# Delta inverse: block transposes on VectorE in place of turns on TensorE, masks made ahead on GpSimd

## The chip, the cores and the metric

One Trainium2 chip, one of its cores. The metric is the device time of one execution in microseconds (us). The engines are TensorE (PE; PEld is its weight load), VectorE (DVE), ScalarE (ACT), GpSimd (POOL) and SyncE (SP). Each takes its instructions in the order in which the program wrote them, and they wait for each other by semaphores.

## What is computed

A model of three layers on 272 tokens of width 1024: a gated delta network with its feed-forward, a short convolution with its feed-forward, and a third block with attention and a Fourier mix. The change touches one step of the first, the chunked delta rule:

```
m = where(strict, einsum("bhnid,bhnjd->bhnij", k_beta, k) * decay, 0.0)
a_mat = eye(CHUNK) + m
u = triangular_solve(a_mat, v_beta, left_side=True, lower=True)
w = triangular_solve(a_mat, k_beta * exp(g)[..., None], left_side=True, lower=True)
```

The kernel doesn't solve; it forms the inverse of each triangular matrix.

## The kernel before, in words

The tokens are handled as 17 blocks of 128 rows: two for each of 8 heads, and one (MB) that holds the 16 meta tokens of all heads. They are worked on in five groups: groups 0 to 3 have four blocks, group 4 has the meta block alone.

`bn` holds the matrix m of each block, negated and laid out transposed; `gu` holds the inverse as it grows. The two 64-row halves of a block (LOW, HIGH) are inverted side by side. It starts with pairs (`first_inverse`, level 0). Then each level doubles the size of the inverted diagonal blocks: with D the inverse so far and L the coupling block below the diagonal, it needs D times L times D. So for a step (l, g), level l of group g, there are

- `x_mm` (L1987): X = bn times the turned inverse, 4 blocks x 2 halves x 64x64 matmuls, 8 matmuls in the program, each of which shows as two in the trace;
- `mask_x` (L1223) on DVE: copies X from PSUM to `ex` and keeps only the coupling block of this level, by a multiplication with a constant mask;
- `y_mm` (L2007): Y = ex times the inverse;
- `add_y` (L1233) on DVE: the inverse in `gu` grows by Y;
- `turn` (L2029) on PE: transposes the new inverse by a matmul with the identity, as `x_mm` of the next level wants it; `turned` (L614) on ACT copies it from PSUM to `gt`.

Level 6 (TOP) couples LOW with HIGH: here `turn` is a transpose of the LOW half (L2026), X and Y are L1984 and L2004, ACT's `unfold` copies the HIGH half beside, and POOL clears a corner (L501). Group 4 is finished after level 3.

The order is written out by hand. The list STEPS has 32 steps (l, g), beginning with the gates of groups 0 to 3 (level 0) and going up the levels with the groups in turn. All engines walk along it. At step j, PE issues `y_mm` of step j-2, the turns of step j-3 (and of level 0 of step j-2), then `x_mm` of step j; DVE does `add_y` of step j-2, the first inverse of step j-1, `mask_x` of step j. Other work is tied to steps:

- at level-0 steps the gates (decay matrices): ACT exponentials and copies, DVE `gate_diff` and `gate_products` (L1186, L1201, L1203), POOL's two products with the decay (L488, L491), and weight units on PE between them;
- at ten steps `turn_rows` (L1970), transposes of four blocks of keys or values on PE, which ACT copies (L644);
- at steps 13 to 27 eleven parts of the rotary angles on DVE (L1071 to L1097, 18 instructions on 32 rows), and at 16, 18 and 21 a weight split (L415);
- at step 24 `meta_v0`, whose values POOL spreads over the heads (L494), and at step 27 `meta_s0` on PE (L2045), which waits for that; at step 29 `meta_o0`.

After the list come `ks_mm` (L2063, state products), the last `y_mm`, and a weight unit.

DVE's part of a step:

```
if step_at(j - 2)[0]:
    add_y(step_at(j - 2))
...
if step_at(j - 1)[0] == 0:
    first_inverse(step_at(j - 1)[1])
if l == 0:
    gate_products(g)
elif l:
    mask_x((l, g))
```

Of the kernel before, what the change touches and what calls it, by code (L numbers as in the profile page):

```python
# [15 lines left out]
P = 128  # L16
# [31 lines left out]
AFTER_GATES = 5  # L48
# [22 lines left out]
TURNS = [m for j in range(len(STEPS) + 3) for m in turns_of(j)]  # L71
TURN_AT = {m: i for i, m in enumerate(TURNS)}
ONE_BANK_TURNS = sum(len(turns_of(j)) for j in range(AFTER_GATES))


# [91 lines left out]
def build(nc, io):  # L167
    ctx = ExitStack()
    with ctx:
# [217 lines left out]
        def turn_bank(i):  # L387

            return ps[7] if i >= ONE_BANK_TURNS and (i - ONE_BANK_TURNS) % 2 == 0 else ps[3]

# [91 lines left out]
        def _(pool):  # L482


            for g, i in OPENS_AT.items():
                b0, n = GROUPS[g]
                pool.wait_ge(kq_read, i + 1)
# [4 lines left out]

            pool.wait_ge(v0_read, 1)
# [25 lines left out]
        def _(act):  # L519
# [85 lines left out]
            def turned(m):  # L605

                l, g = m
                b0, n = GROUPS[g]
                i = TURN_AT[m]
                if l == 0:  # L610
                    act.wait_ge(qg_ready, OPENS_AT[g] + 1)
                act.wait_ge(mm_turn, i + 1)
                part = LOW if l == TOP - 1 else slice(0, P)
                nc.scalar.activation(gt[part, b0:b0 + n, LOW], halves_at(turn_bank(i), n, part), ACT.Copy).then_inc(tu_ready, 1)  # L614
# [417 lines left out]
        def _(dve):  # L1032
# [203 lines left out]
            for j in range(len(STEPS) + 2):  # L1236
# [13 lines left out]
                elif l:  # L1250
                    mask_x((l, g))
# [1356 lines left out]
```

## Time and profile before

| | |
|---|---|
| median of 3 runs | 1286.99 us (1286.51 to 1289.04) |
| the profiled execution | 1286.66 us, its span 1284.7 us |
| mean granted TensorE clock, of full speed | 0.998 |
| busy: PE, PEld, DVE, ACT, POOL | 98%, 94%, 77%, 53%, 4% |

The span is the time from the first to the last instruction. Times within the trace count from its start. A matmul's end is modelled, since matmuls overlap in the engine, so how fast PE works is read from the distance of the starts. "Idle before" names what an engine waited for last.

### The profile page before, as it was taken

What the parts mean: (1) busy time and instruction counts of PE and PEld (TensorE: products, weight loads), DVE (VectorE), ACT (ScalarE), POOL (GpSimd) and SP (SyncE); (2) the same over time, 40 slices, a digit from 0 to 9 for tenths busy, and PEclk for the clock granted to TensorE, in tenths of its full rate; (3) what the DMA queues carried; (4) which work ended last, traced back from release to release, by engine and by line L of the source; (5) the groups of instructions that cost most, each with busy time, mean ns of one, the idle gap of its engine ahead of it and who ended that gap; (6) DMA issues with size and microseconds to landing.
All of it is one profiled execution on the core that took longest, in us unless ns stands there. A gap on an engine that the chain in (4) does not pass through costs nothing.

```text
span 1284.7 us, 29083 instructions
## 1 busy us (share of the span) xinstructions
PE 1255.6 (98%) x10579; PEld 1208.9 (94%) x10579; DVE 994.9 (77%) x1818; ACT 685.4 (53%) x1117; POOL 54.7 (4%) x93
## 2 busy tenths in 40 slices
PE   9999999999999999999999999999999999999997
PEld 8998898999999999999998899998899999999986
DVE  6897749998878898998877787775566768877654
ACT  6866445655543544665554565554365566655541
POOL 0012000000001000000000000000000000000000
PEclk9999999999999999999999999999999999999999
DMA  7541123688888588388875366665455336666651
GB/s 270 155 125 35 52 83 116 224 292 269 289 284 287 190 301 285 115 309 270 280 249 169 99 204 186 183 199 192 136 173 189 119 112 183 195 180 184 225 179 34
DMA packets 64778, 244.74 MB, mean 191 GB/s; under 512 B 7200, under 2 KB 8512, under 8 KB 64704
## 3 DMA queue, kind: packets, MB, share of 16 engines
q1 hardware_dynamic: 54048, 204.77, 48.8%
q0 software_dynamic: 10656, 38.93, 9.7%
q8 instruction: 52, 0.85, 0.3%
q14 instruction: 22, 0.18, 0.0%
HBM read 242.63 MB, written 1.05 MB: 190 GB/s over the span
## 4 chain that ended last, share of the span: by engine, by line
PE 79%; DVE 3%; ACT 1%; issue 1%; DVEq 0%; ACTq 0%
PE ps L1805 18%; PE ps L1804 18%; PE ps L1806 18%; PE ps L2170 10%; PE ps L2171 5%; PE ps L1819 1%; PE ps L1825 1%; PE ps L1820 1%; PE ps L2315 1%; PE ps L2317 1%; PE ps L2316 1%; DVE wlo L415 1%; PE ps L2426 1%; PE ps L2220 0%; DVE xb L1447 0%
## 5 line engine op out<-in xcount | busy, mean ns | idle before, releaser
L1804 PE MATMUL ps<-hhi,whi 128*128 128x258 f32 (+4 forms) x1952 | 557.4, 286 | 2.7 <-DVE hlo L1052 1.6
L408 ACT ACTIVATE whi<-raw 128x1024 fp32r<-128x1024 f32 (+1 forms) x360 | 400.3, 1113 | 292.7 <-PE ps L1806 169.9
L1805 PE MATMUL ps<-hlo,whi 128*128 128x258 f32 (+4 forms) x1952 | 555.5, 285 | 0.0
L1806 PE MATMUL ps<-hhi,wlo 128*128 128x258 f32 (+4 forms) x1952 | 550.1, 282 | 0.0
L415 DVE TENSOR_TENSOR wlo<-raw,whi 128x1024 fp32r<-128x1024 f32 (+1 forms) x360 | 463.5, 1293 | 86.4 <-ACT whi L408 81.8
L1804 PEld LDWEIGHTS ps<-hhi,whi 128*128 128x128 f32 x1952 | 369.9, 190 | 5.2 <-DVE wlo L415 4.2
L1806 PEld LDWEIGHTS ps<-hhi,wlo 128*128 128x128 f32 x1952 | 371.3, 190 | 0.0
L1805 PEld LDWEIGHTS ps<-hlo,whi 128*128 128x128 f32 x1952 | 369.9, 189 | 0.3
L2170 PE MATMUL ps<-aboth,whi 128*128 128x512 f32 x528 | 185.3, 395 | 0.0
L2171 PE MATMUL ps<-aboth,wlo 128*128 128x256 f32 x528 | 147.9, 280 | 0.0
L2170 PEld LDWEIGHTS ps<-aboth,whi 128*128 128x128 f32 x528 | 99.1, 188 | 22.9
L2171 PEld LDWEIGHTS ps<-aboth,wlo 128*128 128x128 f32 x528 | 99.4, 188 | 0.0
L1322 DVE SCALAR_TENSOR_TENSOR ring<-ring,cb 128x1024 f32<-128x1024 f32 x72 | 87.6, 1218 | 0.2 <-DMA ring<-in_ada_w 0.2
L1804 PE MATMUL ps<-aboth,whi 128*128 128x260 f32 (+1 forms) x240 | 68.2, 284 | 0.3 <-DVE aboth L1535 0.3
L1806 PE MATMUL ps<-aboth,wlo 128*128 128x260 f32 (+1 forms) x240 | 67.9, 283 | 0.0
L1805 PE MATMUL ps<-aboth,whi 128*128 128x260 f32 (+1 forms) x240 | 67.6, 282 | 0.0
L512 POOL DMA_DIRECT2D ring<-in_ada_w x70 | 36.9, 528 | 385.7 <-DVE ring L1322 385.7
L748 ACT ACTIVATE tb<-ps,vec 128x260 f32<-128x260 f32 (+1 forms) x44 | 20.9, 474 | 51.3 <-PE ps L1806 51.1
L1804 PEld LDWEIGHTS ps<-aboth,whi 128*128 128x128 f32 x240 | 45.2, 188 | 0.6 <-DVE aboth L1535 0.5
L1806 PEld LDWEIGHTS ps<-aboth,wlo 128*128 128x128 f32 x240 | 45.2, 188 | 0.0
L1805 PEld LDWEIGHTS ps<-aboth,whi 128*128 128x128 f32 x240 | 45.2, 188 | 0.1
L1819 PE MATMUL ps<-hhi,whi 128*128 128x258 f32 (+3 forms) x160 | 40.4, 291 | 4.5 <-ACT hhi L811 2.7
(419 smaller groups left out, 1554.0 us busy)
## 6 DMA issues: line engine op xcount, KB each, us to landing
raw<-in_w_up SPq DMA_DIRECT2D x176, 512.0 KB, 4.1
raw<-in_w_down SPq DMA_DIRECT2D x64, 704.0 KB, 4.2
ring<-in_ada_w POOLq DMA_DIRECT2D x72, 512.0 KB, 5.0
raw<-in_w_mix SPq DMA_DIRECT2D x48, 512.0 KB, 3.5
raw<-in_w_a_in SPq DMA_DIRECT2D x32, 512.0 KB, 3.6
raw<-in_w_b_cx SPq DMA_DIRECT2D x16, 512.0 KB, 4.9
raw<-in_w_a_out SPq DMA_DIRECT2D x8, 512.0 KB, 3.6
raw<-in_w_b_gate SPq DMA_DIRECT2D x8, 512.0 KB, 4.4
```

The lines of the kernel that those rows point to most:

```text
L408: nc.scalar.activation(whi[:, s, 0:blocks * P], raw[:, s, 0:blocks * P], ACT.Copy).then_inc(hi_split, 1)
L415: nc.vector.tensor_tensor(wlo[:, s, 0:blocks * P], raw[:, s, 0:blocks * P], whi[:, s, 0:blocks * P], ALU.subtract).then_inc(lo_split, 1)
L512: pool.dma_start(ring[:, o, :], io["ada_w"][i * 2 + o]).then_inc(ld_ada[o], 16)
L748: nc.scalar.activation(tb[:, p, 0:n], ps[s0][:, 0:n], ACT.Copy, scale=col(j * 3 + taps)).then_inc(f_tap, 1)
L1322: nc.vector.scalar_tensor_tensor(ring[:, r, :], ring[:, r, :], 1.0, cb[:], ALU.mult, ALU.mult, accum_out=small[:, bass.ds(o + 440, 1)]).th ...
L1804: nc.tensor.matmul(out, whi[:, s, w], rhi(k0 + k), start=first and k == 0, stop=False)
L1805: nc.tensor.matmul(out, whi[:, s, w], rlo(k0 + k), start=False, stop=False)
L1806: ins = nc.tensor.matmul(out, wlo[:, s, w], rhi(k0 + k), start=False, stop=last and k == blocks - 1)
L1819: nc.tensor.matmul(ps[s][:, 0:n], whi[:, s, w], hhi[:, k, 0:n], start=k == 0, stop=False)
L1820: nc.tensor.matmul(ps[s][:, 0:n], wlo[:, s, w], hhi[:, k, 0:n], start=False, stop=False)
L2170: nc.tensor.matmul(both, whi[:, s, w], aboth[:, :, h0 + k, 0:SEQ], start=s % 2 == 0 and k == 0, stop=False)
L2171: ins = nc.tensor.matmul(both[:, 0:SEQ], wlo[:, s, w], ahi[:, h0 + k, 0:SEQ], start=False, stop=end)
```

## The change

- The turns of levels 0 to 4 leave PE, and their copies leave ACT. After `first_inverse` and after `add_y`, DVE transposes `gu` in blocks of 32x32 (`turn_blocks`), into the HIGH columns of `gu`, which lie unused until the top level. Up to level 5 the inverse consists of diagonal blocks of at most 32x32, so that this is the transpose that `x_mm` wants. The turns of level 5 stay (4 of them).
- The mask is applied to `bn` instead of to X, for levels 2 to 5. POOL does this (`mask_level`), in two instructions of 64 rows for each (l, g), in the order of the steps, each after the one before. It comes after the gate products of groups 0 to 3; those of group 4 follow (2, 1), and L494 comes after all 36. `x_mm` waits for its mask.
- For levels 2 to 6 ACT copies X to `ex` (`copy_x`); level 1 keeps DVE's `mask_x`.

```diff
-    late = [step_at(j - 3)] if step_at(j - 3)[0] else []
-    first = [step_at(j - 2)] if step_at(j - 2)[0] == 0 else []
-    return [(l, g) for l, g in late + first if (l + 1, g) in MERGE_AT]
+    l, g = step_at(j - 3)
+    return [g] if l == TOP - 1 else []
+BLOCK_TURNS = [(l, g) for j in range(len(STEPS) + 2) for l, g in
+               ([step_at(j - 2)] if step_at(j - 2)[0] else []) + ([step_at(j - 1)] if step_at(j - 1)[0] == 0 else [])
+               if l < TOP - 1 and (l + 1, g) in MERGE_AT]
+BLOCK_TURN_AT = {m: i for i, m in enumerate(BLOCK_TURNS)}
+MASKS = [(l, g) for l, g in MERGE_AT if 1 < l < TOP]
+MASK_AT = {m: i for i, m in enumerate(MASKS)}
...
+        def masked(l, half, b0, n):
+            tile, side = {2: (ex, HIGH), 3: (gt, HIGH), 4: (gt, LOW), 5: (ex, HIGH)}[l]
+            return tile[half, b0:b0 + n, side]
...
-            for g, i in OPENS_AT.items():
+            def open_group(g):
                 b0, n = GROUPS[g]
+                i = OPENS_AT[g]
                 pool.wait_ge(kq_read, i + 1)
                 nc.gpsimd.tensor_tensor(ca[:, b0:b0 + n, :], ca[:, b0:b0 + n, :], ex[:, b0:b0 + n, :], ALU.mult).then_inc(ca_ready, 1)
                 pool.wait_ge(d_exp, 2 * i + 2)
                 q_ = blocks_at(1, b0, n)
                 nc.gpsimd.tensor_tensor(q_, q_, gt[:, b0:b0 + n, :].rearrange("p b t -> p (b t)"), ALU.mult).then_inc(qg_ready, 1)
+            def mask_level(m):
+                l, g = m
+                b0, n = GROUPS[g]
+                if l == 2:
+                    pool.wait_ge(m_ready, OPENS_AT[g] + 1)
+                    pool.wait_ge(qg_ready, max(OPENS_AT[g] + 1, WIDE_GATES))
+                if l == TOP - 1:
+                    pool.wait_ge(mm_x, MERGE_AT[2, g] + 1)
+                for i, half in enumerate(HALVES):
+                    if MASK_AT[m] or i:
+                        pool.wait_ge(l_masked, 2 * MASK_AT[m] + i)
+                    nc.gpsimd.tensor_tensor(masked(l, half, b0, n), bn[half, b0:b0 + n, half],
+                                            bcast(cm[half, C_LEVEL + l, HIGH], n), ALU.mult).then_inc(l_masked, 1)
+            for g in range(WIDE_GATES):
+                open_group(g)
+            for m in MASKS:
+                if m == (2, 2):
+                    pool.wait_ge(l_masked, 2 * MASK_AT[m])
+                    open_group(WIDE_GATES)
+                    pool.wait_ge(qg_ready, WIDE_GATES + 1)
+                mask_level(m)
+            pool.wait_ge(l_masked, 2 * len(MASKS))
             pool.wait_ge(v0_read, 1)
...
-                nc.scalar.activation(gt[part, b0:b0 + n, LOW], halves_at(turn_bank(i), n, part), ACT.Copy).then_inc(tu_ready, 1)
+                nc.scalar.activation(gt[LOW, b0:b0 + n, LOW], halves_at(turn_bank(i), n, LOW), ACT.Copy).then_inc(tu_ready, 1)
+            def copy_x(m):
+                (l, g), j = m, MERGE_AT[m]
+                b0, n = GROUPS[g]
+                part, sign = (HIGH, -1.0) if l == TOP else (slice(0, P), 1.0)
+                act.wait_ge(mm_x, j + 1)
+                nc.scalar.activation(ex[part, b0:b0 + n, LOW], halves_at(ps[j % 2], n, part), ACT.Copy, scale=sign).then_inc(x_copied, 1)
...
-                for m in turns_of(j):
-                    turned(m)
-                    if m[0] == TOP - 1:
-                        unfold(m[1])
+                for t in turns_of(j):
+                    turned(t)
+                if STEPS[j] in COPIES_AT:
+                    copy_x(STEPS[j])
+                for t in turns_of(j):
+                    unfold(t)
...
+                dve.wait_ge(gu0_ready, OPENS_AT[g] + 1)
+                turn_blocks(g)
+            def turn_blocks(g):
+                b0, n = GROUPS[g]
+                nc.vector.transpose(gu[:, b0:b0 + n, HIGH], gu[:, b0:b0 + n, LOW]).then_inc(block_turned, 1)
             def mask_x(m):
                 (l, g), j = m, MERGE_AT[m]
                 b0, n = GROUPS[g]
                 dve.wait_ge(mm_x, j + 1)
-                if l == 1:
-                    dve.wait_ge(ca_ready, OPENS_AT[g] + 1)
-                if l == TOP:
-                    nc.vector.tensor_scalar(ex[HIGH, b0:b0 + n, LOW], halves_at(ps[j % 2], n, HIGH), -1.0, None, ALU.mult).then_inc(x_ready, 1)
-                else:
-                    nc.vector.tensor_tensor(ex[:, b0:b0 + n, LOW], halves_at(ps[j % 2], n),
-                                            bcast(cm[:, C_LEVEL + l, LOW], n), ALU.mult).then_inc(x_ready, 1)
+                dve.wait_ge(ca_ready, OPENS_AT[g] + 1)
+                nc.vector.tensor_tensor(ex[:, b0:b0 + n, LOW], halves_at(ps[j % 2], n),
+                                        bcast(cm[:, C_LEVEL + l, LOW], n), ALU.mult).then_inc(x_masked, 1)
...
+                if m in BLOCK_TURN_AT:
+                    dve.wait_ge(gu_ready, j + 1)
+                    turn_blocks(g)
...
-                elif l:
+                elif l == 1:
...
+            def x_taken(m):
+                if m[0] == 1:
+                    pe.wait_ge(x_masked, FIRST_AT[m] + 1)
+                else:
+                    pe.wait_ge(x_copied, COPIES_AT[m] + 1)
             def x_mm(m):
                 (l, g), j = m, MERGE_AT[m]
                 b0, n = GROUPS[g]
-                pe.wait_ge(tu_ready, TURN_AT[l - 1, g] + 1)
+                if l == TOP:
+                    pe.wait_ge(tu_ready, TURN_AT[g] + 1)
+                else:
+                    pe.wait_ge(block_turned, BLOCK_TURN_AT[l - 1, g] + 1)
+                if m in MASK_AT:
+                    pe.wait_ge(l_masked, 2 * MASK_AT[m] + 2)
                 if j > 1:
-                    pe.wait_ge(x_ready, j - 1)
+                    x_taken(MERGES[j - 2])
                 else:
                     pe.wait_ge(tiles_read, SLOTS + U_Z + j + 1)
                 for b in range(b0, b0 + n):
                     to = slice((b - b0) * HALF, (b - b0 + 1) * HALF)
                     if l == TOP:
                         last = nc.tensor.matmul(ps[j % 2][HIGH, to], bn[LOW, b, HIGH], gt[LOW, b, LOW], start=True, stop=True)
-                    else:
-                        for half in HALVES:
-                            last = nc.tensor.matmul(ps[j % 2][half, to], bn[half, b, half], gt[half, b, LOW], start=True, stop=True)
+                        continue
+                    for half in HALVES:
+                        low_left = masked(l, half, b, 1)[:, 0, :] if m in MASK_AT else bn[half, b, half]
+                        last = nc.tensor.matmul(ps[j % 2][half, to], low_left, gu[half, b, HIGH], start=True, stop=True)
                 last.then_inc(mm_x, 1)
...
-                    for half in HALVES:
-                        last = nc.tensor.matmul(turn_bank(i)[half, to], gu[half, b, LOW], ident[half, half], start=True, stop=True)
...
-        out.append(-1.0 * ((i >> (l + 1) == j >> (l + 1)) & (i >> l & 1 == 1) & (j >> l & 1 == 0)))
+        level = -1.0 * ((i >> (l + 1) == j >> (l + 1)) & (i >> l & 1 == 1) & (j >> l & 1 == 0))
+        if l > 1:
+            level[:, HALF:] = np.tile(level[0:HALF, 0:HALF].T, (2, 1))
+        out.append(level)
```

## Rows read from the trace of the kernel before

**Rows 1.** The page: span, busy time by engine, the chain that ended last.

```profile
span 1284.7 us, 29083 instructions
...
PE 1255.6 (98%) x10579; PEld 1208.9 (94%) x10579; DVE 994.9 (77%) x1818; ACT 685.4 (53%) x1117; POOL 54.7 (4%) x93
...
PE 79%; DVE 3%; ACT 1%; issue 1%; DVEq 0%; ACTq 0%
```

**Rows 2.** By windows: stretch, length, busy us (instructions) per engine, clock, DMA share, GB/s.

```profile
100.00:140.00 40.00, 38.70 (x864) 35.55 (x864) 30.74 (x74) 23.29 (x70) 7.08 (x6) 1.00 0.19 55
```

**Rows 3.** Groups by shape, 95 to 165 us: busy us, mean ns, idle before, releaser.

```profile
L2029 PE MATMUL ps<-cm,gu 64*64 64x64 f32 x332 | 13.9, 221 | 1.2 <-DVE gu L1212 0.8 <-DVE gu L1233 0.4
...
L415 DVE TENSOR_TENSOR wlo<-raw,whi 128x1024 fp32r<-128x1024 f32 x7 | 9.0, 1292 | 1.0 <-ACT whi L408 1.0
L1223 DVE TENSOR_TENSOR ex<-ps,cm 128x256 f32<-128x256 f32 x20 | 8.4, 422 | 5.1 <-PE ps L1987 4.8
...
L614 ACT ACTIVATE gt<-ps 128x256 f32<-128x256 f32 x20 | 7.7, 384 | 8.0 <-PE ps L2029 8.0
```

**Rows 4.** Timeline, one cycle of the stage: start, duration, engine, line.

```profile
118.12 0.42 PEld L1970 LDWEIGHTS ps<-cm,kvq 128*128 128x128 f32 x4
...
118.23 0.42 DVE L1223 TENSOR_TENSOR ex<-ps,cm 128x256 f32<-128x256 f32 x1
...
118.70 0.55 PEld L2007 LDWEIGHTS ps<-gu,ex 64*64 64x64 f32 x16 [0.17 <-DVE ex L1223]
...
119.16 0.55 PEld L2029 LDWEIGHTS ps<-cm,gu 64*64 64x64 f32 x16
...
119.63 0.55 PEld L1987 LDWEIGHTS ps<-gt,bn 64*64 64x64 f32 x16
...
119.90 0.38 ACT L614 ACTIVATE gt<-ps 128x256 f32<-128x256 f32 x1
```

**Rows 5.** Timeline, landmarks from the mask of (1,2) to the last Y.

```profile
116.32 0.42 DVE L1223 TENSOR_TENSOR ex<-ps,cm 128x256 f32<-128x256 f32 x1
...
147.41 0.54 PEld L1987 LDWEIGHTS ps<-gt,bn 64*64 64x64 f32 x16
...
148.02 0.30 PEld L2045 LDWEIGHTS ps<-rr,ktm 128*128 128x128 f32 x2
...
152.06 0.42 DVE L1233 TENSOR_TENSOR gu<-gu,ps 128x256 f32<-128x256 f32 x1
...
157.88 0.54 PEld L2004 LDWEIGHTS ps<-gu,ex 64*64 64x64 f32 x8
```

**Rows 6.** Timeline of POOL, 102 to 146 us.

```profile
102.49 2.26 POOL L491 TENSOR_TENSOR kvq<-kvq,gt 128x512 f32<-128x512 f32 x1
107.57 1.29 POOL L488 TENSOR_TENSOR ca<-ca,ex 128x512 f32<-128x512 f32 x1 [2.82 <-ACT ca L634]
108.82 1.45 POOL L491 TENSOR_TENSOR kvq<-kvq,gt 128x512 f32<-128x512 f32 x1
...
115.13 0.45 POOL L491 TENSOR_TENSOR kvqm<-kvqm,gt 128x128 f32<-128x128 f32 x1
144.06 1.90 POOL L494 TENSOR_TENSOR rr<-vn,vec 128x1024 f32<-128x1024 f32 x1 [28.47 <-ACT vn L662]
```

**Rows 7.** Timeline of DVE: beside POOL and without it.

```profile
98.78 0.85 DVE L1210 TENSOR_TENSOR gu<-bn,cm 64x256 f32<-64x256 f32 x2
...
106.42 1.13 DVE L1201 SCALAR_TENSOR_TENSOR bn<-ps,small,ex 128x128 f32<-128x128 f32 x4 [0.50 <-PE ps L1956]
...
108.31 2.24 DVE L1210 TENSOR_TENSOR gu<-bn,cm 64x256 f32<-64x256 f32 x2
...
136.94 0.29 DVE L1071 TENSOR_SCALAR sb<-tb 32x256 f32<-32x256 f32 x1
...
144.45 0.43 DVE L1223 TENSOR_TENSOR ex<-ps,cm 128x256 f32<-128x256 f32 x1 [0.44 <-PE ps L1987]
144.91 1.20 DVE L1071 TENSOR_SCALAR sb<-ab 32x256 f32<-32x256 f32 x1
```

More of the change, by code:

```diff
@@ L47 @@
 WIDE_GATES = 4
-AFTER_GATES = 5
 ROWS_AT = {7: 0, 9: 1, 11: 2, 13: 3, 14: 4, 16: 5, 18: 6, 19: 7, 22: 8, 24: 9}
@@ L64, in turns_of @@
 def turns_of(j):
-    late = [step_at(j - 3)] if step_at(j - 3)[0] else []
-    first = [step_at(j - 2)] if step_at(j - 2)[0] == 0 else []
-    return [(l, g) for l, g in late + first if (l + 1, g) in MERGE_AT]
-TURNS = [m for j in range(len(STEPS) + 3) for m in turns_of(j)]
-TURN_AT = {m: i for i, m in enumerate(TURNS)}
-ONE_BANK_TURNS = sum(len(turns_of(j)) for j in range(AFTER_GATES))
+    l, g = step_at(j - 3)
+    return [g] if l == TOP - 1 else []
+TURNS = [g for j in range(len(STEPS) + 3) for g in turns_of(j)]
+TURN_AT = {g: i for i, g in enumerate(TURNS)}
+BLOCK_TURNS = [(l, g) for j in range(len(STEPS) + 2) for l, g in
+               ([step_at(j - 2)] if step_at(j - 2)[0] else []) + ([step_at(j - 1)] if step_at(j - 1)[0] == 0 else [])
+               if l < TOP - 1 and (l + 1, g) in MERGE_AT]
+BLOCK_TURN_AT = {m: i for i, m in enumerate(BLOCK_TURNS)}
+MERGES = [m for m in STEPS if m[0] > 0]
+FIRST_AT = {m: i for i, m in enumerate(m for m in MERGES if m[0] == 1)}
+COPIES_AT = {m: i for i, m in enumerate(m for m in MERGE_AT if m[0] > 1)}
+MASKS = [(l, g) for l, g in MERGE_AT if 1 < l < TOP]
+MASK_AT = {m: i for i, m in enumerate(MASKS)}
 N_A = 262
@@ L387, in turn_bank @@
         def turn_bank(i):
-            return ps[7] if i >= ONE_BANK_TURNS and (i - ONE_BANK_TURNS) % 2 == 0 else ps[3]
+            return ps[7] if i % 2 else ps[3]
+        def masked(l, half, b0, n):
+            tile, side = {2: (ex, HIGH), 3: (gt, HIGH), 4: (gt, LOW), 5: (ex, HIGH)}[l]
+            return tile[half, b0:b0 + n, side]
         def halves_at(bank, n, part=slice(0, P)):
@@ L1992, in y_mm @@
                 b0, n = GROUPS[g]
-                pe.wait_ge(x_ready, j + 1)
+                x_taken(m)
                 if j == 0:
@@ L2008, in y_mm, with turn @@
                 last.then_inc(mm_y, 1)
-            def turn(m):
-                (l, g), i = m, TURN_AT[m]
+            def turn(g):
+                i = TURN_AT[g]
                 b0, n = GROUPS[g]
-                if l == 0:
-                    pe.wait_ge(gu0_ready, OPENS_AT[g] + 1)
-                else:
-                    pe.wait_ge(gu_ready, MERGE_AT[m] + 1)
-                if i == ONE_BANK_TURNS:
+                pe.wait_ge(gu_ready, MERGE_AT[TOP - 1, g] + 1)
+                if i < 2:
                     pe.wait_ge(m_ready, WIDE_GATES)
                     pe.wait_ge(kq_read, WIDE_GATES)
-                free = i if i < ONE_BANK_TURNS else i - 1
-                if free > 0:
-                    pe.wait_ge(tu_ready, free)
+                else:
+                    pe.wait_ge(tu_ready, i - 1)
                 for b in range(b0, b0 + n):
                     to = slice((b - b0) * HALF, (b - b0 + 1) * HALF)
-                    if l == TOP - 1:
-                        last = nc.tensor.transpose(turn_bank(i)[LOW, to], gu[LOW, b, LOW], ident[LOW, LOW])
-                        continue
-                    for half in HALVES:
-                        last = nc.tensor.matmul(turn_bank(i)[half, to], gu[half, b, LOW], ident[half, half], start=True, stop=True)
+                    last = nc.tensor.transpose(turn_bank(i)[LOW, to], gu[LOW, b, LOW], ident[LOW, LOW])
                 last.then_inc(mm_turn, 1)
@@ L2071, in _ @@
                     y_mm(step_at(j - 2))
-                for m in turns_of(j):
-                    turn(m)
+                for t in turns_of(j):
+                    turn(t)
                 if l == 0:
```

11 lines of the change are left out of this document (4 added, 7 removed).

## The prediction

> **What bounds the kernel now.** I read the page first. TensorE (PE) is busy for 98% of the span, and the chain that ended last is PE for 79% of it [rows 1]: time that PE gains or loses in a stage reaches the end, as long as nothing else becomes the last to be ready. The table by windows shows the stage of the change: the delta inverse runs from the gates (about 85 us) to 158 us, from 100 to 140 us DMA is busy 19%, and VectorE (DVE) is the second busiest engine with 30.7 of 40 us [rows 2]. So weights aren't the limit here, and nothing behind the stage is changed: what is won or lost in it is passed on.
>
> The groups by shape give the prices [rows 3], the timeline of one cycle shows the chain [rows 4]. PE issues a batch of 16 small matmuls every 0.47 us (119.16, 119.63). The engine that reads a batch starts 0.74 us after the batch began (119.16 to 119.90), and PE goes on about 0.05 us after a reader ends (118.23 plus 0.42, then 118.70). PE is dense here, but only just: DVE waits for it, and in places it for DVE.
>
> The landmarks [rows 5]: DVE masks the first product of (1,2) at 116.32; PE issues X of (5,3) at 147.41 and the meta state (L2045) at 148.02; DVE adds Y of (5,3) at 152.06; the last Y batch starts at 157.88 and ends 0.54 later, at 158.4.
>
> **The change, part by part.**
>
> *Turns leave PE.* 332 matmuls go [rows 3]: 20 batches of 16 and 3 of 4, 20 x 0.47 + 3 x 0.12 = 9.8 us of PE time. This is the most that the change can give, if PE stayed the limit.
>
> *ScalarE.* 23 turn copies of 0.38 us go, 22 copies of first products of the same shapes come. I cost this at nothing: the copy has the place of DVE's mask in the chain, and ScalarE stood idle for 8.0 us before the turn copies [rows 3], so it isn't full. Without that cover each copy would cost its 0.38. In the top level ScalarE has one operation more per group, which I count below.
>
> *DVE.* 22 masks go, of 0.42 us (two are smaller); 23 block transposes come. The trace has no transpose. The nearest rows are masks of the same 128x256 shape, 0.42 us [rows 3]; from below stands 0.29, a one-operand instruction from SBUF with 256 columns [rows 7]; from above 0.84, two passes. I take the mask's, 0.45 with the step to the next instruction. DVE's total is then even, but not its place: four transposes fall among the gates, where DVE has no mask to give up. By the Trainium skill, "VectorE: DVE Perf Modes", section on the three transpose paths, a 128x128 bf16 block transpose takes 311 ns; with 128 more columns at its clock of 0.96 GHz that is an estimate of 0.44 us, and the sum would be some 0.3 us higher by it.
>
> *GpSimd (POOL).* 18 masks in two halves, 32 of 64x256 and 4 of 64x64, enter a queue that stood idle for 28.47 us [rows 6]. Price: 128x512 took 1.29 us and 128x128 took 0.45, so 2.2 ns a column and 0.17 fixed: 0.73 for 256 columns, 0.31 for 64. Bounds: 0.48 (1024 columns took 1.90) and 1.29 (strided halves as dear as the whole block). Each half waits for the one before it; I add 0.07: 0.80 and 0.38. Queued behind: the gates of group 4 and the meta product L494 (1.90 us), for which PE's meta state waits.
>
> *The lock between DVE and POOL.* This decides. L1071 took 0.29 us alone and 1.20 beside L494, ending 0.15 after it; two L1210 took 0.85 together, and 2.24 beside POOL's masking of group 3; L491 took 2.26 beside a weight split, where its shape takes 1.29 [rows 6, 7]. They exclude each other when DVE has two SBUF operands, or one in a fast form. An instruction with one operand from PSUM kept its 0.43 beside L494 (144.45) [rows 7]. The transpose has one SBUF operand; I take it as free, like the mask, and if it is not, each loses 0.3. The Trainium skill, "SBUF — State Buffer", section on who interferes with whom, says that the loser blocks until the other's whole instruction is over. The row is milder: the last L1210 ended at 110.55, 0.28 after POOL (108.82 plus 1.45), with part of its 0.42 hidden. By that rule as it stands the sum would be about 2 us worse.
>
> **The sum.**
>
> *Entry, up to the mask of (1,2).* DVE is nearly full among the gates: 0.50 us of waiting at 106.42 [rows 7]. Three transposes cost 3 x 0.45 - 0.5 = +0.85 there. PE's three saved turns are of no use, since Y of (1,0) waits for DVE. POOL then starts its level-2 masks just when DVE forms the first inverse of group 3; DVE is blocked there now too, so I add only 0.15. Group 4's gates move by this 1.0 us, and by the transpose of (1,0), of which I count half: 0.2. Its three small first-inverse instructions meet POOL's masks of (2,2) and (2,3) at 0.5 us each, +1.5; the transposes of (1,1) and (0,4) stand before the mask too, partly in idle time: +0.3. Together **+3.0**: 116.3 becomes 119.3.
>
> *From the mask of (1,2) to the add of (5,3).* Now 35.7 us (116.32 to 152.06). DVE's work after the change: 17 adds and 14 transposes at 0.45 (13.95), 5 small ones (1.3), 3 masks (1.15), 3 weight splits of 1.22 (3.75 with gaps), 18 rotary-angle instructions (11 of 0.29, 7 of 0.42, 6.6 with gaps): 26.75. Under the lock, while POOL is busy, come 3 splits and about 11 of the angle instructions. Ten of these 14 find POOL at work 8 times in 10 with half of 0.65 us left: 0.26 each. Four directly follow another one, and POOL takes the lock in between: 0.5 each. Together +4.6. DVE waits for PE in steps 9 to 12 (PE 4.6 us with two row turns of 0.58 [rows 4], DVE 3.9: 0.7), and at the end, where X of (5,3), the meta state (1.9) and three batches lie between DVE's last transpose and the last add (1.7). Sum 33.75, so **-2.0**. PE needs 19 steps x 0.94 + ten row turns, less small groups: about 21.5 us. It is no longer the limit, and that is where the 9.8 us go.
>
> *POOL in the same stretch.* Group 4's product ends at 116.9 (now 115.13 plus 0.45, moved by 1.3); 28 x 0.80 + 4 x 0.38 = 23.9; 5.5 us of DVE's work in between: 146.3; L494 to 148.2. X of (5,3) comes 4.1 us before the add, at 148.9: L494 is 0.7 us early.
>
> *Top level.* Now 6.4 us from the add of (5,3) to 158.4. The chain alone (add, turn, copy, X, copy, 2 us of state products, Y) is 4.7; with ScalarE's third operation per group I count **-1.0**.
>
> Total: +3.0 - 2.0 - 1.0 = 0. The profiled execution took 1286.66 us (its span of 1284.7 and 1.96 around it), so **1286.7 us**; the median shown, 1286.99, is 0.3 above that execution. About 0.2%, 2.6 us, is what a measurement of this kernel can tell from no change.
>
> **Rivals.**
>
> 1. *The lock costs little* (DVE's second instruction gets in before POOL, or POOL is done before the angles start). The 4.6 us and some 2 us of the entry go: 1280.1. For it: PE does give up 9.8 us. Against it: every meeting of the two in [rows 6, 7] shows a wait. A transpose of 0.29 would give 18 x 0.16 = 2.9, a lock half as dear 3.3. Chance of all that ends faster by over 0.2%: 0.28.
>
> 2. *POOL becomes the limit.* From a half-mask of 0.825 us on (0.7 spare over 28 of them), L494 is ready after X of (5,3), and PE stands before the meta state with the rest of the last two levels behind it: 2.8 us for each 0.1 us. At 1.0 us the end is +4.9, 1291.6; at 1.29 it is +13. For it: 36 masks stand in one queue ahead of L494, and no row has strided halves with a wait between. Against it: the spare POOL time, 28.47 us, covers my price. Chance 0.22 for over 2.6 us.
>
> 3. *The transpose is dear.* At 0.84, 18 of them add 18 x 0.42 = 7.6 us: 1294.3. If they fall under the lock, 14 x 0.3 = 4.2: 1290.9. Chance 0.10.
>
> **How the numbers follow.** No difference has 0.40; faster 0.28; slower 0.32 (rivals 2 and 3). The forecast's own range is 1284.1 to 1289.3. For 8 in 10 the range takes in rival 1 (down to 1280.0), and rivals 2 and 3 up to 1294.0; it leaves out masks near their upper bound, and two gains at once.
>
> **What the profile after would show.** L2029 is gone. PE's idle time before X and Y batches is clearly up, released by DVE. Transposes take about 0.42 and do not stretch beside POOL; angle instructions take 0.5 to 1.0. POOL is busy almost without a break from 117 to 146, half-masks near 0.73, and L494 ends at 148; the last Y ends near 158.4. I would be wrong if transposes stretch, if L2045 waits for POOL, or if DVE keeps its durations beside the masks: in that last case the end comes some 6 us earlier.

## The result, and the profile after

The changed kernel takes 1290.37 us (median of 21 runs, 1288.11 to 1292.28), the kernel before 1287.29 in the same sessions: a ratio of 1.0024, interval 1.0018 to 1.0030. It is 3.1 us slower. The prediction was no difference, 1286.7 us. 1290.4 lies outside the forecast's own range (1284.1 to 1289.3) and inside the wider one, which took in the rivals (1280.0 to 1294.0).

The page of the changed kernel: span and busy time by engine.

```profile
span 1288.7 us, 28439 instructions
...
PE 1248.4 (97%) x10247; PEld 1201.4 (93%) x10247; DVE 1000.7 (78%) x1819; ACT 685.4 (53%) x1116; POOL 81.1 (6%) x129
```

Against [rows 1], TensorE (PE) has 332 matmuls and 7.2 us less and GpSimd (POOL) 26.4 us more; VectorE (DVE) has 5.8 us more, though its instructions are one more in all. The groups by shape, 95 to 165 us, answer to [rows 3]: busy us, mean ns, idle before, releaser.

```profile
L2071 PE MATMUL ps<-gu,ex 64*64 64x64 f32 x332 | 15.2, 231 | 11.0 <-DVE gu L1281 5.6 <-DVE ex L1271 4.9 <-ACT ex L657 0.5
L519 POOL TENSOR_TENSOR ex<-bn,cm 64x256 f32<-64x256 f32 x16 | 13.4, 836 | 1.8 <-POOL ex L519 0.3
...
L519 POOL TENSOR_TENSOR gt<-bn,cm 64x256 f32<-64x256 f32 x16 | 12.5, 782 | 1.3
L1264 DVE STREAM_TRANSPOSE gu<-gu 128x256 f32<-128x256 f32 x20 | 8.9, 445 | 0.7
L1281 DVE TENSOR_TENSOR gu<-gu,ps 128x256 f32<-128x256 f32 x20 | 8.3, 418 | 6.7 <-PE ps L2071 6.4
L427 DVE TENSOR_TENSOR wlo<-raw,whi 128x1024 fp32r<-128x1024 f32 x5 | 7.5, 1505 | 0.0
L657 ACT ACTIVATE ex<-ps 128x256 f32<-128x256 f32 x16 | 6.1, 383 | 11.1 <-PE ps L2051 11.1
```

PE now stands 11 us ahead of its Y batches (L2071), nearly all of it for DVE, which sets this stage now. The 20 wide transposes (L1264) take 445 ns in the mean and 447 at most. The splits (L427) went from 1.2 or 1.3 to 1.5 us.

To compare executions, whose start of the stage differs by up to 2 us, I measure **the inverse** from a gate instruction on DVE to the start of the last Y batch. The landmark, which the expectations below call the first gate instruction, is that of group 2; the gates of groups 0 and 1 lie ahead of it. In the kernel before, the gates of groups 0 and 2:

```profile
86.23 1.12 DVE L1186 SCALAR_TENSOR_TENSOR ex<-ps,small,never 128x128 f32<-128x128 f32 x4
...
96.61 1.12 DVE L1186 SCALAR_TENSOR_TENSOR ex<-ps,small,never 128x128 f32<-128x128 f32 x4
```

With the last Y at 157.88 [rows 5] that is 61.27 us. In the changed kernel's timeline, with the mask of (1,2) and the add of (5,3) between:

```profile
86.12 1.12 DVE L1231 SCALAR_TENSOR_TENSOR ex<-ps,small,never 128x128 f32<-128x128 f32 x4
...
96.97 1.12 DVE L1231 SCALAR_TENSOR_TENSOR ex<-ps,small,never 128x128 f32<-128x128 f32 x4
...
118.88 0.72 DVE L1271 TENSOR_TENSOR ex<-ps,cm 128x256 f32<-128x256 f32 x2
...
156.19 0.42 DVE L1281 TENSOR_TENSOR gu<-gu,ps 128x256 f32<-128x256 f32 x1 [0.82 <-PE ps L2071]
...
162.11 0.68 PE L2068 MATMUL ps<-gu,ex 64*64 64x64 f32 x8
```

That is 65.14 us, 3.9 more. It leaves out the first of the new transposes, which DVE does ahead of group 2's gate: from gate to gate it takes 10.85 us here and 10.38 before. Counted from group 0's gate the changed kernel needs 75.99 us in place of 71.65, 4.3 more; the span grew by 4.0. Behind the inverse nothing changed. Two things in this trace were in no term of the sum. The first is the end of the inverse:

```profile
148.34 1.90 POOL L533 TENSOR_TENSOR rr<-vn,vec 128x1024 f32<-128x1024 f32 x1 [4.40 <-ACT vn L705]
...
148.95 1.44 DVE L1116 TENSOR_SCALAR sb<-ab 32x256 f32<-32x256 f32 x1
150.42 0.42 DVE L1117 TENSOR_TENSOR ab<-ab,sb 32x256 f32<-32x256 f32 x1
150.87 0.75 DVE L1281 TENSOR_TENSOR gu<-gu,ps 128x256 f32<-128x256 f32 x2
151.35 0.41 PE L2085 MATMUL ps<-cm,gu 64*64 64x64 f32 x4 [1.59 <-DVE gu L1281]
151.69 0.68 PE L2051 MATMUL ps<-gu,ex 64*64 64x64 f32 x16
152.30 1.98 PE L2101 MATMUL ps<-rr,ktm 128*128 128x512 f32 x4
...
154.94 0.42 DVE L1281 TENSOR_TENSOR gu<-gu,ps 128x256 f32<-128x256 f32 x1 [2.80 <-PE ps L2071]
```

POOL's meta product rr (L533) had waited 4.40 us, not for its masks but for the meta value from ScalarE. Angle part 9 (L1116) meets it and takes 1.44 us, the add of (5,0) comes behind that, and PE stands 1.59 us for the add. X of (5,3) follows at 151.69 (147.41 before, [rows 5]).

The second is PE's clock. Windows of the changed kernel, then one of the kernel before (busy us per engine, granted clock, DMA share, GB/s):

```profile
112.00:118.00 6.00, 5.26 (x74) 4.55 (x74) 4.00 (x12) 1.60 (x7) 3.61 (x7) 0.72 0.01 3
...
142.00:148.00 6.00, 4.40 (x74) 3.84 (x72) 4.91 (x11) 1.88 (x7) 1.87 (x2) 0.72 0.27 91
```

```profile
142.00:148.00 6.00, 5.53 (x142) 4.95 (x140) 4.94 (x11) 2.53 (x9) 1.90 (x1) 1.00 0.10 37
```

In the kernel before the granted clock was 1.00 through the stage. In the changed kernel it is 0.72 in its two windows, and 0.50 (1.2 GHz) for part of each, after PE had stood still.

### The profile page after: what moved, and what is told of

Read it like the earlier page. It is cut to its first block, busy times and chain, and to the rows that moved or that the text cites. A ratio compares the mean times of both kernels' runs of the same rounds, so it can differ in the third digit from the quotient of the medians.

```text
span 1288.7 us, 28439 instructions
## 1 busy us (share of the span) xinstructions
PE 1248.4 (97%) x10247; PEld 1201.4 (93%) x10247; DVE 1000.7 (78%) x1819; ACT 685.4 (53%) x1116; POOL 81.1 (6%) x129
## 4 chain that ended last, share of the span: by engine, by line
PE 85%; DVE 10%; ACT 2%; issue 1%; DMA 1%; DVEq 0%; ACTq 0%; SPq 0%
PE ps L1855 19%; PE ps L1856 19%; PE ps L1857 18%; PE ps L2226 9%; PE ps L2227 5%; DVE wlo L427 3%; DVE tb L1150 2%; PE ps L1870 2%; PE ps L1876 2%; PE ps L1871 1%; DMA raw<-in_w_a_in 1%; PE ps L2371 1%; PE ps L2372 1%; PE ps L2373 1%; ACT whi L420 1%
## 5 line engine op out<-in xcount | busy, mean ns | idle before, releaser
L427 DVE TENSOR_TENSOR wlo<-raw,whi 128x1024 fp32r<-128x1024 f32 (+1 forms) x360 | 464.4, 1295 | 86.4 <-ACT whi L420 81.9
```

Source lines behind the costliest of these rows:

```text
L427: nc.vector.tensor_tensor(wlo[:, s, 0:blocks * P], raw[:, s, 0:blocks * P], whi[:, s, 0:blocks * P], ALU.subtract).then_inc(lo_split, 1)
```

## The experiments

All ran beside the kernel before. Times are medians; the inverse comes from each profile, first from group 2's gate, then from group 0's. The second is the one to compare kernels with and without DVE's transposes by.

| kernel | gate of group 2 | last Y | inverse | from group 0 | time | ratio to before |
|---|---|---|---|---|---|---|
| before | 96.61 | 157.88 | 61.27 | 71.65 | 1287.29 | 1 |
| before_again | 97.41 | 158.69 | 61.28 | 71.67 | 1287.42 (one run) | |
| after | 96.97 | 162.11 | 65.14 | 75.99 | 1290.37 | 1.0024 (1.0018 to 1.0030) |
| after_again_a | 96.89 | 162.78 | 65.89 | 76.73 | 1291.42 (one run) | |
| after_again_b | 97.44 | 160.70 | 63.26 | 74.10 | 1289.37 (one run) | |
| before_plus_masks | 97.02 | 161.99 | 64.97 | 75.35 | 1291.63 | 1.0029 (1.0017 to 1.0041) |
| no_masks | 96.65 | 155.64 | 58.99 | 69.83 | 1284.59 | 0.9978 (0.9969 to 0.9988) |
| late9 | 97.16 | 159.92 | 62.76 | 73.59 | 1288.16 | 1.0009 (1.0000 to 1.0018) |
| s0_only | 97.76 | 165.09 | 67.33 | 78.16 | 1291.34 | 1.0030 (1.0018 to 1.0042) |
| clock_fill | 97.28 | 160.54 | 63.26 | 74.10 | 1290.91 | 1.0023 (1.0013 to 1.0032) |
| fill_early | 97.33 | 161.75 | 64.42 | 75.26 | 1290.39 | 1.0023 (1.0013 to 1.0033) |
| fill_late | 96.76 | 160.04 | 63.28 | 74.12 | 1290.78 | 1.0024 (1.0015 to 1.0033) |
| late9_fill | 97.28 | 160.42 | 63.14 | 73.98 | 1289.30 | 1.0014 (1.0005 to 1.0023) |
| rope_later | 97.17 | 156.55 | 59.38 | 70.22 | 1284.70 | 0.9978 (0.9969 to 0.9987) |
| before_rope_later | 98.15 | 157.89 | 59.74 | 70.13 | 1286.48 | 0.9993 (0.9984 to 1.0002) |
| plus_masks_rope_later | 97.18 | 159.83 | 62.65 | 73.04 | 1289.12 | 1.0010 (1.0001 to 1.0019) |
| rope_later_fill | 97.21 | 156.71 | 59.50 | 70.34 | 1284.19 | 0.9973 (0.9964 to 0.9982) |
| rope_later_s0 | 97.46 | 154.88 | 57.42 | 68.25 | 1283.69 | 0.9968 (0.9957 to 0.9980) |
| before_rope_later_s0 | 97.27 | 156.99 | 59.72 | 70.11 | 1285.97 | 0.9990 (0.9981 to 0.9999) |
| turns0_pe | 96.36 | 153.46 | 57.10 | 67.48 | 1283.34 | 0.9967 (0.9956 to 0.9978) |

### The masks, taken away and alone

no_masks takes POOL's masks out of the changed kernel:

```
-MASKS = [(l, g) for l, g in MERGE_AT if 1 < l < TOP]
+MASKS = []
...
-low_left = masked(l, half, b, 1)[:, 0, :] if m in MASK_AT else bn[half, b, half]
+low_left = cm[half, C_PAIR, HIGH] if l > 1 else bn[half, b, half]
```

> The changed kernel without GpSimd's 36 half-masks: levels 2 to 5 multiply by a plane of zeros, so the coupling blocks of these levels are left out; GpSimd's last gate product follows the other four at once. Lock theory (VectorE's angle and split instructions are stretched by about 4.4 us beside GpSimd's masks, and that is what made the stage longer): the angle and split group loses about 4.4 us, the stretch from the mask of (1,2) to the add of (5,3) falls from 37.3 to about 33 us, and the kernel from 1290.4 to about 1286. Wait theory (VectorE now waits on a longer round of TensorE, ScalarE, TensorE for each merge, and time that VectorE saves becomes waiting): the stretch falls by at most 1.5 us, with VectorE's idle time ahead of L1281 up by 3 us or more; the kernel stays at 1289 or above.

before_plus_masks gives the kernel before POOL's new program, with `masked(...)` replaced by `ex[half, b0:b0 + n, HIGH]`.

> The kernel before with the changed kernel's 36 half-masks on GpSimd, in the same places, into the upper half of ex that nobody reads there. Nothing is taken off any other engine. Lock theory: VectorE's angles and splits are stretched as in the changed kernel, and the kernel takes 3.5 to 5 us more than before (about 1291). Wait theory: in the kernel before VectorE stands 10 us in the stage, takes up most of the stretching there, and the kernel is 1.5 us slower at most.

no_masks took 5.8 us off the changed kernel, before_plus_masks put 4.0 us (by its ratio 3.7) on the kernel before. Both signs speak for the lock theory; the wait theory wanted 1.5 us at most in each. In no_masks the gain is larger than the lock's 4.4 us (the stretch took 31.83 us in place of 37.31, and about 33 was expected), so something else went with the masks there. The groups of before_plus_masks, whose PE clock was 1.00 in the windows from 106 to 120 and from 140 to 162 us:

```profile
L511 POOL TENSOR_TENSOR ex<-bn,cm 64x256 f32<-64x256 f32 (+1 forms) x36 | 27.6, 766 | 3.4 <-POOL ex L511 0.5
...
L419 DVE TENSOR_TENSOR wlo<-raw,whi 128x1024 fp32r<-128x1024 f32 x5 | 6.6, 1322 | 0.0
L1115 DVE SCALAR_TENSOR_TENSOR tb<-ab,tb 32x256 f32<-32x256 f32 x3 | 2.3, 764 | 0.1
```

and those of no_masks, the same instruction of the angles:

```profile
L1128 DVE SCALAR_TENSOR_TENSOR tb<-ab,tb 32x256 f32<-32x256 f32 x3 | 1.3, 417 | 0.1
```

764 ns beside the masks, 417 without. In before_plus_masks the mask of (1,2) comes 21.10 us after the first gate instruction (19.71 before), the add of (5,3) 38.05 us later (35.74), the last Y 5.82 after that (5.82): 1.4 of the masks' price is at the entry, 2.3 in the stretch. (The entry is the part up to the mask of (1,2), the stretch that from there to the add of (5,3).)

### The angles, moved out

rope_later moves all angle parts behind the inverse:

```
-                if j in ROPE_AT:
...
-                    rope_angles(ROPE_AT[j])
...
+                    for part in range(6):
+                        rope_angles(part)
...
```

> The changed kernel with all eleven parts of the angle computation moved out of the inverse to VectorE's idle stretches behind it (parts 0 to 5 ahead of the first update of the state, 6 to 10 among the later splits). They take 10.6 us of VectorE in the inverse. If VectorE's work sets the stage (lock theory and its sum), the stage falls by 6 us or more and the kernel to 1283 to 1286, as the idle stretches behind take the parts without delay. If the round of waits sets it, VectorE's idle time ahead of L1281 grows by what the angles leave, the stage falls by 2 us at most, and the kernel stays at 1288 or above.

before_rope_later is the kernel before with the same move.

> The kernel before with the same move of the eleven angle parts behind the inverse as in rope_later: the control for that run. There the parts run beside little of GpSimd's work and take 7.2 us. If VectorE's work sets the stage in the kernel before as well, this falls by 3 to 6 us to 1282 to 1285 and is level with rope_later or ahead of it: then moving the angles and not the change made rope_later fast. If VectorE's waits in the kernel before (about 10 us in the stage) hide the angles, it stays within 1.5 us of 1287.6 and rope_later is ahead by the change.

plus_masks_rope_later is before_plus_masks with it.

> The kernel before with GpSimd's 36 half-masks and with the angles moved behind the inverse. Lock theory: only the three splits and the instructions of the gates still run from SBUF to SBUF beside the masks, so the masks, which cost 4.0 us with the angles in their place, now cost at most 2 us over before_rope_later (splits 1.59 to 1.67 us in place of 1.21, two of the three, and 1 us at the gates). Rival (the masks cost by something else than the instructions that VectorE runs beside them, as by memory traffic that slows every engine): they cost 3.5 us or more here too.

rope_later fell by 5.7 us, the control by 0.8 or 1.0. So DVE's work sets the stage in the changed kernel and not in the one before, where waits hide most of the angles. Without the angles the change is ahead by 1.8 us in the medians. The two profiles don't place this in the inverse, which takes 70.22 and 70.13 us from group 0's gate: 1.4 us of the lead lies ahead of that gate (86.33 against 87.76), and what it consists of stays open. In plus_masks_rope_later the masks still cost 2.6 us, between the two expectations: by the landmarks 1.4 us is the entry (21.08 against 19.68), which the lock's figure had as 1, and 1.5 the stretch (35.75 against 34.24). That falls short of the rival's 3.5, yet is 0.6 over the lock's bound. The trace has most of it. At the entry three instructions of the first inverses take 0.83, 0.88 and 0.76 us beside the masks, in place of 0.43, 0.45 and 0.23. In the stretch the three splits take 4.56 us in place of 3.66; of the remaining 0.6, some 0.4 is a pause of PE inside a Y batch (ahead of 147.35) for which the trace names no wait. The rival is refuted by the instructions that read PSUM: the masks on DVE take 421 ns beside POOL and 423 without, the adds 420 both times.

rope_later showed the next limit, in its timeline:

```profile
144.79 1.90 POOL L533 TENSOR_TENSOR rr<-vn,vec 128x1024 f32<-128x1024 f32 x1
...
146.74 1.98 PE L2105 MATMUL ps<-rr,ktm 128*128 128x512 f32 x4 [1.25 <-POOL rr L533]
...
149.39 0.42 DVE L1281 TENSOR_TENSOR gu<-gu,ps 128x256 f32<-128x256 f32 x1 [4.63 <-PE ps L2075]
```

rr now follows the last mask with no wait of its own, and PE stands for it ahead of the meta state: POOL is the limit, the prediction's second rival, one move later.

### The end of the inverse

late9 moves the last two angle parts alone:

```
-ROPE_AT = {..., 24: 8, 25: 9, 27: 10}
+ROPE_AT = {..., 24: 8, 28: 9, 29: 10}
```

> The changed kernel with the last two angle parts alone moved, from steps 25 and 27 to steps 28 and 29. In the changed kernel part 9's L1116 takes 1.44 us beside GpSimd's rr at 148.95, the add of (5,0) comes behind it at 150.87, and TensorE stands 1.59 us ahead of its turn. Collision theory (that meeting at the end of the inverse is what the wait terms of the sum missed): TensorE's standing goes, X of (5,3) comes 1.3 to 1.9 us sooner and the kernel takes 1288.3 to 1289.2. Rival (the meta state's matmuls, 2 us on TensorE ahead of the Y of (5,2), set the end either way): within 0.5 us of 1290.4.

s0_only moves the meta state's matmuls alone (`META_S0, META_O0` from 27, 29 to 29, 31).

> The changed kernel with the meta state's two matmuls and the meta output moved two steps back on TensorE, angles where they are. In the changed kernel these matmuls run from 152.30 to 154.2 between the X of (5,3) and the Y of (5,2), and VectorE stands 2.80 us ahead of the add of (5,2). If they are on the path, VectorE's standing falls to about 0.9 us and the kernel takes 1288 to 1289; if the collision of part 9 with rr sets it, the matmuls only move, and the kernel stays within 0.5 us of 1290.4.

late9 took 2.2 us off, a little past the collision theory's range. In its timeline the add of (5,0) follows the last transpose at 148.72, and PE reaches the turn and X of (5,3) without standing:

```profile
149.16 0.41 PE L2085 MATMUL ps<-cm,gu 64*64 64x64 f32 x4
149.50 0.68 PE L2051 MATMUL ps<-gu,ex 64*64 64x64 f32 x16
150.12 1.13 PE L2101 MATMUL ps<-rr,ktm 128*128 128x512 f32 x2
```

X of (5,3) comes 52.34 us after the first gate instruction, against 54.72 in the changed kernel; from the mask of (1,2), which leaves the clock's early fall out, 29.95 against 32.81, or 31.54 in after_again_b below, whose clock stayed up there. late9 takes more than the meeting away: part 9 costs 0.7 us ahead of the add of (5,0) even when it meets nothing, so what the meeting and what the place cost isn't told apart. s0_only gained nothing (its time went up by 1.0, more than either outcome had). DVE's wait ahead of the add of (5,2) did fall, to 0.74, but the meta state's matmuls then ran at a clock of 0.50 (154 to 160 us) and took 3.7 us in place of 1.9, in an execution that was the slowest of six (1294.83), so it doesn't tell cleanly what the place alone is worth.

Both moves together are rope_later_s0 and its control:

> rope_later with the meta state's two matmuls moved two steps back on TensorE, behind the first X products of the top level, and the meta output with them. In rope_later GpSimd's product rr follows the last mask and ends at 146.69, TensorE stands 1.25 us for it ahead of the meta state, and VectorE then stands 4.63 us ahead of the add of (5,2). If GpSimd has become the limit at this place, the stage ends 1 to 2.5 us earlier and the kernel takes 1282.5 to 1284. Rival: the meta chain (state, output, first product with the state) is then late behind the stage and the kernel stays at 1284.7 or goes above.

> The kernel before with both moves of rope_later_s0: the control for that run. before_rope_later took 1286.5. If the meta state's place costs nothing in the kernel before, where rr ends at 148.2 and X of (5,3) at 147.9, this stays within 0.6 us of 1286.5, and the change with both moves is ahead of the kernel before with both by 2 to 3 us. If the place costs the same 1 us there, it takes 1285.5, and the change's lead is 1.8 us.

In rope_later_s0 the meta state no longer stands ahead of the last adds:

```profile
145.75 0.42 DVE L1281 TENSOR_TENSOR gu<-gu,ps 128x256 f32<-128x256 f32 x1 [1.24 <-PE ps L2075]
...
147.00 0.42 DVE L1281 TENSOR_TENSOR gu<-gu,ps 128x256 f32<-128x256 f32 x1 [0.83 <-PE ps L2075]
147.83 1.98 PE L2105 MATMUL ps<-rr,ktm 128*128 128x512 f32 x4
```

The 4.63 us wait is gone, and the kernel takes 1283.69 us, 0.32% below the kernel before. The control stays at 1285.97, so with both obstacles moved the change is worth 2.3 us (2.8 by the ratios); 1.9 of it stands in the inverse from group 0's gate (68.25 against 70.11).

turns0_pe gives the level-0 turns of that kernel back to PE and ScalarE:

> rope_later_s0 with the five turns of level 0 given back to TensorE (matmul with the identity) and copied by ScalarE into the same place, where both engines stand at the entry of the stage (110 to 119 us). VectorE loses five transposes, 1.9 us, from the stretch in which it sets the pace. Entry theory (the transposes of level 0 are part of the 2.56 us by which the entry grew): the mask of (1,2) comes 1 to 2 us sooner and the kernel takes 1282 to 1283. Rival (GpSimd's masks or the round through two engines take up what is saved): within 0.5 us of 1283.7, or above.

1283.34 us, 0.35 below rope_later_s0 with overlapping intervals: the rival's figure. In the profiles the mask of (1,2) does come 1.0 us sooner, counted from group 0's gate (31.67 against 32.67), but rope_later_s0's clock fell ahead of it (0.50 from 114 to 116 us) and turns0_pe's only at 117; against rope_later_fill (32.13), whose clock was 1.00 up to 118 us, it is 0.5. The entry's transposes cost little.

### The clock

clock_fill keeps PE busy where it stood (`FILL = {6: 12, 23: 3, 24: 6}` matmuls of 128x128 into an unread bank); fill_early has step 6 alone, fill_late 23 and 24, late9_fill and rope_later_fill add all to those kernels.

> The changed kernel with 21 matmuls of 128x128 into a bank that nobody reads, 12 ahead of the first Y and 3 and 6 ahead of the Y of (3,4) and of (4,2), where TensorE stood. Clock theory (the granted clock at 0.50 after the standing made batches of 0.93 to 1.12 us out of such of 0.63 to 0.68, and part of that is on the path): the granted clock stays near 1.00 in 112 to 118 and 144 to 148 us, the batches there come back to about 0.65 us, the stage ends 1.5 to 3 us earlier and the kernel comes to 1287.5 to 1289. Rival (VectorE's order and the lock set the end, TensorE catches up within its waits): the clock is back, but the kernel stays within 0.5 us of 1290.4.

> The changed kernel with the 12 idle matmuls ahead of the first Y alone. If the first fall of the clock (112 to 118 us) is on the path, the mask of (1,2) comes sooner than 21.9 us after the first gate instruction by 0.8 us or more, and the kernel takes 1289 to 1289.6. If VectorE's gates set the entry, it stays within 0.4 us there, and the kernel within 0.5 us of 1290.4.

> The changed kernel with the 9 idle matmuls at steps 23 and 24 alone. If the second fall (144 to 147 us) is on the path, by making the meta value, rr and so the meeting with part 9 late, the inverse takes 63.3 to 64 us in place of 65.1 and the kernel 1288.7 to 1289.5. If the meeting sets the end at any clock, 64.7 to 65.1 and within 0.5 us of 1290.4.

> late9, which took 1288.2 us with an inverse of 62.8 us, with all 21 idle matmuls. If the clock costs the inverse something of its own, 61 to 62 us and a kernel of 1286.7 to 1287.6. If clock_fill's shorter inverse came from moving the meeting with part 9, nothing is left to gain: 62.4 to 62.8 us and within 0.5 us of 1288.2.

> rope_later with the 21 idle matmuls of clock_fill. In rope_later the granted clock was 0.50 from 112 to 118 us, and VectorE has less work to hide it. Clock theory: the entry gets 1 to 2 us shorter and the kernel takes 1283 to 1284. Rival (as clock_fill measured with the angles in place): within 0.5 us of 1284.7.

The clock stayed up where fillers stood, and the medians stayed: within 0.6 us of the changed kernel for the first three and of rope_later for the last; late9_fill was 1.1 above late9, which neither of its outcomes had. fill_early's mask of (1,2) came 21.30 us after the gate, 0.6 sooner than in the changed kernel, between its two outcomes; fill_late's inverse of 63.28 was that of the first outcome, its time that of the second. The windows say why. clock_fill:

```profile
112.00:118.00 6.00, 4.07 (x77) 3.32 (x75) 4.53 (x12) 2.74 (x8) 4.24 (x7) 1.00 0.01 3
...
142.00:148.00 6.00, 5.92 (x127) 5.33 (x127) 5.60 (x14) 2.82 (x9) 2.82 (x2) 1.00 0.32 91
...
918.00:930.00 12.00, 10.09 (x65) 9.32 (x65) 7.33 (x21) 4.82 (x11) 0.53 (x1) 0.86 0.40 129
```

Its inverse was 1.9 us shorter, but near 920 us, in a later stage, the clock fell where the changed kernel's profile has 1.00, and a microsecond of the lead was lost there (PE had stood 1.61 us ahead of 922). In fill_late it fell there too. In fill_early it fell again a little behind the filled place, as it did in late9_fill and rope_later_fill (0.50 from 120 to 122 us):

```profile
120.00:124.00 4.00, 4.00 (x67) 3.48 (x64) 1.64 (x5) 2.09 (x7) 3.44 (x7) 0.60 0.01 4
```

Hence the last three profiles, of the kernels as they are:

> The changed kernel as it is. If the second fall of the clock belongs to it, the granted clock is 0.50 somewhere in 142 to 148 us again and the inverse takes 64.7 to 65.5 us from the first gate instruction to the last Y. If that fall came and went by chance, the clock is 1.00 there and the inverse takes 63 to 63.7 us; the cost of the change to the inverse is then 2 us without the fall, and the fillers had nothing to give back in most executions.

> The changed kernel as it is, profiled a third time, with the same two outcomes as in after_again_a: an inverse of 64.7 to 65.5 us with the second fall, 63 to 63.7 us without it.

> The kernel before as it is. If its inverse is the same in every execution, the first gate instruction to the last Y takes 61.0 to 61.6 us with the clock at 1.00, as in its first profile (61.27).

after_again_a:

```profile
112.00:118.00 6.00, 5.62 (x60) 4.83 (x62) 3.55 (x11) 0.78 (x4) 3.15 (x6) 0.50 0.01 3
...
142.00:148.00 6.00, 4.44 (x124) 4.10 (x121) 5.67 (x13) 2.66 (x9) 2.81 (x3) 1.00 0.29 91
152.00:160.00 8.00, 8.00 (x96) 5.45 (x95) 1.26 (x3) 4.56 (x12) 0.31 (x1) 0.79 0.01 2
```

after_again_b:

```profile
142.00:148.00 6.00, 4.39 (x119) 3.98 (x117) 5.63 (x13) 2.74 (x9) 2.81 (x3) 1.00 0.31 91
152.00:160.00 8.00, 8.00 (x116) 6.48 (x115) 2.09 (x5) 4.92 (x13) 0.92 (x3) 1.00 0.01 2
```

and in its timeline the mask of (1,2) and the last two adds:

```profile
118.74 0.72 DVE L1271 TENSOR_TENSOR ex<-ps,cm 128x256 f32<-128x256 f32 x2
...
153.54 0.42 DVE L1281 TENSOR_TENSOR gu<-gu,ps 128x256 f32<-128x256 f32 x1 [2.80 <-PE ps L2071]
...
154.78 0.42 DVE L1281 TENSOR_TENSOR gu<-gu,ps 128x256 f32<-128x256 f32 x1 [0.82 <-PE ps L2071]
```

The place of the second fall changes between executions of one kernel: 144 us, 152 to 160 us, or none, with an inverse of 65.14, 65.89 or 63.26 us. Neither expectation for after_again_a held: the clock was 1.00 at 144 and fell later. The kernel before had 1.00 and 61.27 and 61.28 us. (clock_fill, at 1.00 in every window of the inverse, has 63.26 too, so the early fall in after_again_b, 0.58 from 114 to 118 us, cost nothing.) So the change costs the inverse 2.0 us without a fall that counts, or 2.45 from group 0's gate (74.10 against 71.65), and up to 2.6 more when the clock falls.

## Why the prediction was wrong

**Where the 3.1 us come from.** The masks alone cost 4.0 us (before_plus_masks), 3.7 of it in the inverse from group 0's gate (71.65 to 75.35). The rest of the change gives back 1.25 us of that at a full clock (75.35 to 74.10), which leaves 2.45, and the falls of the clock take between nothing and 2.6 more. The remaining 0.6 lies within what the falls took: the three profiled executions of the changed kernel, with 74.10, 75.99 and 76.73 us, took 1289.37, 1290.35 and 1291.42. But the fillers didn't show it in a median, so that last part is argued and not shown.

**Terms that held.** *Turns leave PE*, and PE is no longer the limit. *ScalarE at nothing* isn't refuted, and no run isolates it: PE's Y matmuls waited 0.5 us for its copies of 383 ns, their weight loads 4.4. *The transpose* at 0.42 to 0.45 and free of the lock: 445 ns, also beside POOL. *Half-masks* at 0.73: 0.78 and 0.84, above the price taken, yet the masks ended at 143.95, ahead of the predicted 146.3. *The lock* in the stretch, predicted at 4.6 us: the angles took 10.8 us in place of 6.1 (11 of 0.29 and 7 of 0.42) and the three splits 4.5 in place of 3.65; less 1.15 for the meeting with rr, that is 4.4. The mild reading was the right one. By the Trainium skill ("SBUF — State Buffer", on the shared port pair) the loser waits out the whole instruction; L1116 began 0.6 us into rr and ended at 150.39, 0.15 after it, which agrees in the main; alone it takes 0.28, so part of it was done by then.

**The entry, +3.0.** From group 0's gate it measured +2.7 (32.76 against 30.09), and +2.1 with the clock up (32.15 in clock_fill; 32.14 in after_again_b). The lock's part in it, 1.65, is nearly right by before_plus_masks (1.4). The transposes' 1.35 came to 0.7, of which 0.5 ahead of group 2's gate: DVE's waits in the entry, 2.7 us in before_plus_masks, shrank to 1.35 in after_again_b and took the rest up.

**The step that failed: the stretch, -2.0.** It came out at +0.3 with the clock up (36.04 us in after_again_b against 35.74), +1.6 in the changed kernel's first profile. Of the 33.75 the work and the lock, 31.35 together, were even a little high (30.2 in after_again_b); the waits are what failed. The sum had 0.7 in steps 9 to 12 and 1.7 at the end. In after_again_b DVE stood 1.53 us (0.45, 0.77, 0.31) in those steps and 3.62 (2.80, 0.82) at the end, and the meeting with rr put on 0.66, 3.4 more than the sum had. The prediction let rr begin when the masks were done; the row said otherwise: L494 had waited for the meta value, not for POOL [rows 6], and it already met L1071 for 1.20 us [rows 7]. In the kernel before little hung on that: without any angles it gained only 1.0 us (before_rope_later). After the change DVE's order is dense, part 9 stands ahead of the add of (5,0), and PE, with X of (5,3) and the meta state behind it, waits for that add. late9, without part 9 there, is 2.2 us faster, and its stretch takes 34.52 us, 1.2 less than before: of the 2.0 forecast more than half comes back. How much of that is the meeting and how much part 9's own place isn't shown.

**The top level, -1.0.** This step failed too: it stayed (5.92 us from the add of (5,3) to the last Y, against 5.82). The last Y still stands behind 2 us of state products on PE, and no shorter chain into them shows. The three misses add up: 0.95 less at the entry, 2.3 more in the stretch and 1.1 more at the top level make the 2.45 us of after_again_b. That the total came within the wider range is in part luck, since the entry's miss hid over a quarter of the others.

**The rivals.** The first, a cheap lock at 1280.1, is refuted by before_plus_masks (+4.0); its price for the lock, some 6.6 us, is near what no_masks shows (5.8), though more than the lock went there. The second, POOL as the limit, didn't come in the changed kernel (rr waited for ScalarE), but did in rope_later. The third fell with the 445 ns. No rival had the clock, and the forecast had no wait for an add that stands behind a locked instruction.

## What to carry to other kernels

When work moves from a full engine to a half-full one, list what that engine runs ahead of each result that others wait for: an instruction that was harmless there, as the angles were, becomes a delay for all of them. Here work given to GpSimd cost VectorE nothing where VectorE read PSUM or transposed, and stretched its instructions from SBUF to SBUF, which are the ones to move away; the same change lost 3.1 us with them in place and won 2.3 us with them and the meta state out of the way. Compare stages from a landmark inside them, but one that lies ahead of everything the change touches, and look at the granted clock before you price a stretch.

## What the runs showed of the hardware that was not expected

*TensorE's clock answers to its own waiting.* As the engine that others wait for, PE kept 1.00 through the stage in both profiles of the kernel before and in the four of its variants; of the fourteen profiles in which DVE does the turns and PE waits for it, thirteen show a fall within the stage and clock_fill one near 923 us. It was granted 0.50 (1.2 GHz) for stretches of 2 to 6 us after it had stood (no instruction from 110 to 112 us; 0.40 of 2 us busy from 142 to 144), and batches of 16 then start 0.87 to 1.03 us apart in place of 0.47. Which standing brings a fall varied between executions of one kernel. The Trainium skill, "TensorE: Matmul & The Clock Gate", Part 1, says that the moment of a change depends on when the work falls on a clock of the chip's own that doesn't start with the kernel. The three profiles of the changed kernel, with their falls at different places, are compatible with that; no run here shows such a clock.

*Idle matmuls are no cure by themselves.* They held the clock where they stood, while falls came elsewhere (118 to 124, near 923 us). The shortest inverse with them in the changed kernel, 63.26 us, is also that of after_again_b, which has none, and no median fell by more than 0.5 us (rope_later_fill).
